# Strassen's method for the last chunk's gate and up products in a hybrid decoder layer

## What was changed

In the last chunk alone, two gate blocks and two up blocks (pair j of 11) are no longer four units. The K dimension is cut in two halves of 512, the 576 tokens in two of 288 and the output blocks of gate (and of up) in two blocks, and the 2x2 block product is made from seven products per pair, each 24 matmuls of 288 columns, in the order 1, 2, 6, 7, 5, 4, 3. The token sums are made once, from the normalised tokens, in place of the split of the chunk. Products 1, 2 and 4 load stored weight halves; for products 6, 7, 5 and 3, the original float32 quarters are loaded (`q_raw`), summed on VectorE, and split on ScalarE and VectorE. Two accumulators stay open over several products and are read midway; the four results are collected in SBUF (`res2`), and tanh, silu and the split of the gated result act on pairs. `PLAIN` counts the groups that use the old alternation of banks.

```diff
+PRODUCTS = [1, 2, 6, 7, 5, 4, 3]
+MADE_ORDER = [6, 7, 5, 3]
+PAIRS = KF // 2
+def fast_ffn_units():
+    out = []
+    for j in range(PAIRS):
+        out += [("s", j, p) for p in PRODUCTS]
+        if j >= 2 and j % 2 == 0:
+            b = j // 2 - 1
+            out += [("dn", b, i) for i in range(KM * len(FB[b]) // 8)]
+    b = len(FB) - 1
+    return out + [("dn", b, i) for i in range(KM * len(FB[b]) // 8)]
+FAST = fast_ffn_units()
...
+    if _u.kind == "s" and _u.w[2] == PRODUCTS[-1]:
+        _j = _u.w[1]
+        LATE[PART0[_n + 1]].append(("silu", _j))
+        LATE[PART0[_n + (5 if _j >= 2 and _j % 2 == 0 and _j < PAIRS - 1 else 2)]].append(("pair", _j))
...
+    beside("ple", 2, 4, "qload", 0)
+    beside("ple", 2, 12, "sums", 0, 0)
+    for p, i in ((15, 0), (17, 1), (18, 2), (19, 3), (20, 4), (21, 5)):
+        beside("ple", 2, p, "tokens", i)
+    beside("ffn", 3, 1, "sums", 0, 1)
+    for j in range(1, PAIRS):
+        BESIDE[PART0[S_UNIT[(j - 1, 4)]]].append(("qload", j))
+        BESIDE[PART0[S_UNIT[(j, 1)] - 1] + 1].append(("sums", j, 0))
+        BESIDE[PART0[S_UNIT[(j, 1)]] + 1].append(("sums", j, 1))
...
+        def pair_acc(j, other):
+            b = (j + 1 + PLAIN[GROUP[("dn", 3, 0, 0)]] + other) % 2
+            return ps[:, 4 + 2 * b:6 + 2 * b, 0:HW]
...
+                if UNITS[n].kind == "s":
+                    j, p = UNITS[n].w[1:]
+                    w = W_FF + FFN.index(("g", 2 * j + (p == 4)))
+                    cols_ = slice(KM * P // 2, KM * P) if p in (2, 4) else slice(0, KM * P // 2)
+                    for m in (w, w + 1):
+                        sp.wait_ge(w_out[SLOT[FIRST_USE[m]]], 32 * STORES[FIRST_USE[m]])
+                    for to, of, there in ((wh, whd, w_large), (wl, wld, w_small)):
+                        sp.dma_start(to[s][:].bitcast(f32).rearrange("p (u k) -> p u k", u=2),
+                                     of[w:w + 2, :, cols_].rearrange("u p k -> p u k")).then_inc(there[s], 16)
+                    return
...
+            def load_quarters(j):
+                if j == 0:
+                    t = NT + NS - 1
+                    sp.wait_ge(t_pv.sem, t_pv.at(t, 1))
+                    sp.wait_ge(v_um.sem, v_um.at(t, 2 * DB))
+                    sp.wait_ge(v_put.sem, v_put.at(t, 2 * LD))
+                    sp.wait_ge(s_out, 16 * NS)
+                    sp.wait_ge(last_out, 16)
+                for where, p in (("22", 5), ("21", 7), ("11", 6), ("12", 3)):
+                    if j:
+                        sp.wait_ge(m_lo, made_no(j - 1, p))
+                    if j and where == "11":
+                        sp.wait_ge(v_sum, 4 * j)
+                    w = W_FF + FFN.index(("g", 2 * j + (where[0] == "2")))
+                    n = (where[1] == "2") * KM * P // 2
+                    sp.dma_start(q_raw[where][:, :, :], A["w"][w:w + 2, :, n:n + KM * P // 2]
+                                 .rearrange("u p k -> p u k")).then_inc(q_in[where], 16)
...
+            def make(n):
+                j, p = UNITS[n].w[1:]
+                act.wait_ge(v_sum, 4 * j + SUM_NO[p])
+                act.wait_ge(gd, done(BEFORE[n]))
+                A_(wh[SLOT[n]][:], q_raw[SUM_AT[p]][:, :, :].rearrange("p u k -> p (u k)"), ACT.Copy).then_inc(m_hi, 1)
+            def part_copy(n, j, p):
+                if p in (1, 6, 7, 3):
+                    act.wait_ge(gd, done(n))
+                    if p == 1 and j >= 2:
+                        act.wait_ge(v_silu, 2 * (j - 1))
+                    if p == 1 and j == 1:
+                        act.wait_ge(y_out, 16 * KM * 3)
+                    m_, n_ = {1: (0, 0), 6: (1, 0), 7: (1, 1), 3: (0, 1)}[p]
+                    A_(res_quarter(j, m_, n_), pair_acc(j, p == 7), ACT.Copy).then_inc(a_part, 1)
+            def tanh_pair(j):
+                table(TANHS)
+                act.wait_ge(v_part, 3 * j + 3)
+                act.wait_ge(a_part, 4 * j + 4)
+                if j:
+                    act.wait_ge(v_gl, 3 * KF + j)
+                else:
+                    act.wait_ge(v_y, 3 * KM)
+                A_(tab[:, :, :], res2[j % 2][:, 0, :, :], ACT.Tanh, scale=0.5).then_inc(a_tanh, 1)
+            def late_pair(j):
+                act.wait_ge(v_silu, 2 * j + 2)
+                if j >= 2 and j < PAIRS - 1:
+                    act.wait_ge(gd, GROUP[("dn", 3, KM - 1, j // 2 - 1)] + 1)
+                hi, _, fs = fast_g(j)
+                A_(hi[:, fs, :], tab[:, :, :], ACT.Copy, scale=0.5).then_inc(a_gh, 1)
...
+            def token_sum(p):
+                i = NORMS.index("F3") * KM
+                if p in (1, 2, 3):
+                    act.wait_ge(v_nm, i + (4 if p == 1 else KM))
+                    if p == 1:
+                        act.wait_ge(gd, phase_done("out", 3))
+                    at = {1: (0, 0), 2: (1, 0), 3: (1, 1)}[p]
+                else:
+                    act.wait_ge(v_tok, {6: 3, 7: 2, 5: 1, 4: 4}[p])
+                    at = {6: (1, 1), 7: (0, 1), 5: (0, 0), 4: (1, 0)}[p]
+                if p == 5:
+                    act.wait_ge(gd, GROUP[("proj", 2, KM - 1)] + 1)
+                A_(tok[p][0][:, :, :], quarter(*at), ACT.Copy).then_inc(tok_hi, 1)
...
+            def make(n):
+                j, p = UNITS[n].w[1:]
+                s = SLOT[n]
+                dve.wait_ge(m_hi, made_no(j, p))
+                V.tensor_tensor(wl[s][:], q_raw[SUM_AT[p]][:, :, :].rearrange("p u k -> p (u k)"), wh[s][:].bitcast(f32),
+                                ALU.subtract).then_inc(m_lo, 1)
+            def weight_sums(j, late_):
+                q = {w: x[:, :, :] for w, x in q_raw.items()}
+                if late_:
+                    dve.wait_ge(q_in["12"], 16 * (j + 1))
+                    dve.wait_ge(v_sum, 4 * j + 3)
+                    V.tensor_tensor(q["12"], q["12"], q["11"], ALU.subtract).then_inc(v_sum, 1)
+                    return
+                dve.wait_ge(q_in["22"], 16 * (j + 1))
+                dve.wait_ge(q_in["21"], 16 * (j + 1))
+                V.tensor_tensor(q["22"], q["21"], q["22"], ALU.add).then_inc(v_sum, 1)
+                dve.wait_ge(q_in["11"], 16 * (j + 1))
+                dve.wait_ge(v_sum, 4 * j + 1)
+                V.tensor_tensor(q["21"], q["11"], q["21"], ALU.subtract).then_inc(v_sum, 1)
+                dve.wait_ge(v_sum, 4 * j + 2)
+                V.tensor_tensor(q["11"], q["22"], q["11"], ALU.subtract).then_inc(v_sum, 1)
+            def part_add(n, j, p):
+                if p in (2, 5, 4):
+                    dve.wait_ge(gd, done(n))
+                    m_, n_, seen = {2: (0, 0, 1), 5: (1, 1, 3), 4: (1, 0, 2)}[p]
+                    dve.wait_ge(a_part, 4 * j + seen)
+                    to = res_quarter(j, m_, n_)
+                    V.tensor_tensor(to, to, pair_acc(j, p != 5), ALU.add).then_inc(v_part, 1)
+            def silu_pair(j):
+                r_ = res2[j % 2]
+                dve.wait_ge(a_tanh, j + 1)
+                V.scalar_tensor_tensor(tab[:, :, :], tab[:, :, :], 1.0, r_[:, 0, :, :], ALU.add, ALU.mult
+                                       ).then_inc(v_silu, 1)
+                dve.wait_ge(v_silu, 2 * j + 1)
+                V.tensor_tensor(tab[:, :, :], tab[:, :, :], r_[:, 1, :, :], ALU.mult).then_inc(v_silu, 1)
+            def late_pair(j):
+                dve.wait_ge(a_gh, 3 * KF + j + 1)
+                hi, lo, fs = fast_g(j)
+                V.scalar_tensor_tensor(lo[:, fs, :], tab[:, :, :], 0.5, hi[:, fs, :].bitcast(f32), ALU.mult,
+                                       ALU.subtract).then_inc(v_gl, 1)
+            def token_sum(to, left, right, after):
+                dve.wait_ge(tok_lo, after[0])
+                if after[1]:
+                    dve.wait_ge(v_tok, after[1])
+                V.tensor_tensor(quarter(*to), quarter(*left), quarter(*right), ALU.subtract).then_inc(v_tok, 1)
+            def token_small(p, at):
+                dve.wait_ge(tok_hi, TOK_ORDER.index(p) + 1)
+                hi, lo = tok[p]
+                V.tensor_tensor(lo[:, :, :], quarter(*at), hi[:, :, :].bitcast(f32), ALU.subtract).then_inc(tok_lo, 1)
+            def tokens_step(i):
+                if i == 0:
+                    token_small(1, (0, 0))
+                elif i == 1:
+                    token_small(2, (1, 0))
+                elif i == 2:
+                    dve.wait_ge(v_nm, (NORMS.index("F3") + 1) * KM)
+                    token_sum((0, 0), (0, 1), (0, 0), (1, 0))
+                    token_sum((0, 1), (1, 1), (0, 1), (1, 1))
+                    token_small(3, (1, 1))
+                elif i == 3:
+                    token_sum((1, 1), (1, 1), (0, 0), (3, 2))
+                    dve.wait_ge(v_tok, 3)
+                    token_small(6, (1, 1))
+                elif i == 4:
+                    token_small(7, (0, 1))
+                    token_small(5, (0, 0))
+                else:
+                    token_sum((1, 0), (1, 0), (1, 1), (2, 3))
+                    token_small(4, (1, 0))
...
```

(88 more changed lines are left out.)

106 lines of the change are left out of this document (77 added, 29 removed).

## The program it belongs to

```python
h = x + rmsnorm(mix @ w_out, w_post_mix)
f = rmsnorm(h, w_pre_ffn)
f = (silu(f @ w_gate) * (f @ w_up)) @ w_down
h = h + rmsnorm(f, w_post_ffn)
h = h + sigmoid(h @ w_ple_gate) * (p @ w_ple_proj)
```

## Where the time went without the edit

| | |
|---|---|
| time, median of 3 | 2747.11 us (2742.9 to 2749.97) |
| span of the profiled execution | 2743.8 us |
| PE busy, share | 2681.6 us, 98% |
| PEld busy, share | 2245.5 us, 82% |
| DVE busy, share | 1233.3 us, 45% |
| ACT busy, share | 853.4 us, 31% |
| PE in the chain that ended last | 89% |
| bytes moved by DMA | 579.83 MB, mean 211 GB/s |

### Profiler output for the unedited kernel

How to read it: one execution, slowest core, us unless ns; L and a number is a source line. 1 busy time by engine, 2 the same in 40 slices (tenths; PEclk the granted TensorE clock), 3 DMA queues, 4 the chain that set the end, 5 groups by cost and what they waited for, 6 DMA issues and landing times.

```text
span 2743.8 us, 38814 instructions
## 1 busy us (share of the span) xinstructions
PE 2681.6 (98%) x15360; PEld 2245.5 (82%) x15360; DVE 1233.3 (45%) x2155; ACT 853.4 (31%) x1692; POOL 196.6 (7%) x384
## 2 busy tenths in 40 slices
PE   6999999999999999999999999999999999999998
PEld 4777777877787779987777787777787989999998
DVE  5455552655565673134432666344224561111234
ACT  4345532443434443122222343333122431000012
POOL 0032000111000000101110001121000000000000
PEclk9999999999999999999999999999999999999999
DMA  7865577877777696654444576444445575444453
GB/s 256 313 223 183 206 292 244 271 249 246 244 241 265 231 344 203 227 180 171 172 159 174 204 267 235 156 156 172 158 163 186 214 272 185 161 162 169 167 191 142
DMA packets 214308, 579.83 MB, mean 211 GB/s; under 512 B 25824, under 2 KB 64608, under 8 KB 213728
## 3 DMA queue, kind: packets, MB, share of 16 engines
q1 hardware_dynamic: 213488, 575.26, 59.8%
q0 software_dynamic: 640, 2.10, 0.2%
HBM read 430.80 MB, written 147.65 MB: 211 GB/s over the span
## 4 chain that ended last, share of the span: by engine, by line
PE 89%; DVE 5%; ACT 2%; DMA 2%; issue 1%; SPq 1%; POOL 0%; DVEq 0%; ACTq 0%; POOLq 0%
PE ps L2006 59%; PE ps L1923 20%; PE ps L2091 2%; PE ps L2111 1%; PE ps L2173 1%; PE ps L2211 1%; PE ps L2195 1%; PE ps L2200 1%; DMA wld<-wl 1%; DMA wh<-whd 1%; PE ps L2039 1%; DVE ssq L1574 1%; DVE wl L1522 0%; ACT wh L1142 0%; DVE mixF L1605 0%
## 5 line engine op out<-in xcount | busy, mean ns | idle before, releaser
L2006 PE MATMUL ps<-bh,wh 128*128 128x288 f32 (+1 forms) x1696 | 513.7, 346 | 1.8 <-ACT ta L1178 1.3
L2006 PE MATMUL ps<-bl,wh 128*128 128x288 f32 (+1 forms) x1696 | 508.7, 343 | 0.0
L2006 PE MATMUL ps<-bh,wl 128*128 128x288 f32 (+1 forms) x1696 | 508.6, 343 | 0.0
L2006 PEld LDWEIGHTS ps<-bh,wh 128*128 128x128 f32 x1696 | 295.5, 189 | 42.1 <-issue 6.3
L2006 PEld LDWEIGHTS ps<-bh,wl 128*128 128x128 f32 x1696 | 295.7, 189 | 35.8
L2006 PEld LDWEIGHTS ps<-bl,wh 128*128 128x128 f32 x1696 | 295.8, 189 | 33.5
L2006 PE MATMUL ps<-gh,wh 128*128 128x512 f32 (+1 forms) x880 | 289.7, 362 | 9.7 <-issue 4.8
L2006 PE MATMUL ps<-gl,wh 128*128 128x512 f32 (+1 forms) x880 | 284.8, 356 | 0.0
L2006 PE MATMUL ps<-gh,wl 128*128 128x512 f32 (+1 forms) x880 | 284.7, 356 | 0.0
L1536 DVE SCALAR_TENSOR_TENSOR tb<-ta,ps 128x512 f32<-128x512 f32 (+1 forms) x88 | 61.9, 704 | 388.8 <-ACT ta L1161 388.8
L1546 DVE TENSOR_TENSOR mixF<-mixF,ps 128x512 f32<-128x512 f32 (+1 forms) x160 | 112.1, 703 | 240.5 <-PE ps L2006 240.3
(11 more groups left out here) (212 smaller groups left out, 3897.2 us busy)
## 6 DMA issues: line engine op xcount, KB each, us to landing
wh<-whd SPq DMA_DIRECT2D x306, 512.0 KB, 3.7
wl<-wld SPq DMA_DIRECT2D x306, 512.0 KB, 4.6
w_raw<-in_w SPq DMA_DIRECT2D x102, 512.0 KB, 5.0
whd<-wh SPq DMA_DIRECT2D x102, 512.0 KB, 5.5
wld<-wl SPq DMA_DIRECT2D x102, 512.0 KB, 6.3
zt<-zd SPq DMA_DIRECT2D x16, 1024.0 KB, 7.7
zd<-zst SPq DMA_DIRECT2D x56, 256.0 KB, 5.0
res_m<-in_x SPq DMA_DIRECT2D x24, 256.0 KB, 6.3
```

Of the source, the lines that this page charges most:

```text
L2006: last = MM(out, ww[SLOT[n]][:, w_], xx[:, kk, r_], start=(j == 0 and x == 0), stop=(j == len(ks) - 1 and x == 2))
```

## A guess before measuring

The prediction took TensorE to bound the last chunk's feed-forward, busy for the whole window. Its terms summed as 2747 - 35 + 37 = 2749 us, so no change; it forecast 2748 us, range 2724 to 2768 us.

## Timing with the edit

The kernel now needs 1.5% more time.

| | before | changed |
|---|---|---|
| time, median | 2747.14 us (2742.9 to 2749.97) | 2787.72 us (2786.57 to 2788.55) |
| ratio | | 1.0150, interval 1.0135 to 1.0164 |
| span of the profiled execution | 2743.8 us | 2784.7 us |
| PE busy, matmuls | 2681.6 us, 15360 | 2669.9 us, 15096 |
| granted clock in the last chunk's feed-forward | 1.00 | 0.94 |

A forecast was written before the change was run, and what follows sets the result against it.

The forecast's parts named there:

- The saving, -35 us: Last chunk's feed-forward: 1848 matmuls replace 2112, 264 fewer at the same width, all on TensorE's path, -35 us.
- four to five us each, +27 in all: Six transitions straight from pair to pair: product 7 ready near 14.5 us, wanted at 9.6; 4 to 5 us each, +27.
- a chain of operations on ScalarE and VectorE: Between pairs: three sums end about 5 us in, then large part, tanh, silu, small parts, addition for product 7 near 14.5 us.
- Start, +4 us: First pair: token sums, eleven passes of 1.36 us instead of eight of 0.75, hold product 7, +4 us.
- Changes to and from down units, +6 us: Where pairs and down units meet: waits for both accumulator banks, +6 us.
- The rival in the prediction: Six transitions: quarters land late enough at higher traffic to cost 8 us each, about 2767 us; chance of slower 0.33.

## Afterwards

### Why the prediction was wrong

The forecast was 2748 us, between 2724 and 2768 us; the changed kernel took 2787.7 us, 40.6 us more than the kernel before. That has one main cause: the four float32 quarters of the next pair (2 MB) were requested between the stored halves of the next product 1 and those of the next product 2. In six of ten transitions between pairs TensorE stood 4.4 to 5.6 us at product 2, and then ran 3 to 6 us at half clock. With those four requests moved, and nothing else, the kernel took 2750.2 us instead of 2787.7; with the quarters not loaded after the first pair it took 2746.8.

- **The saving, -35 us: right.** 2904 matmuls at 132.8 ns instead of 3168. A version with the same seven products, the requests moved, narrower waits for accumulators and a reordered start took 2730.9 us, 16 us under the kernel before, though its stage still loses 22 us to waits and slow matmuls.
- **"four to five us each, +27 in all" at the six transitions: right in size by luck, wrong in place.** Measured 30.2 us in six stops. The prediction let the quarters' late landing hold product 7 through a chain of operations on ScalarE and VectorE. It saw that they land behind 1 MB of stored halves, and did not ask what stands behind them: the halves of product 2, which TensorE wants sooner than anything that chain makes. The chain itself was well reckoned. In the transition at 2388.9 us the three sums ended 6.0 us into the pair (forecast 5), and VectorE came to the addition that product 7 waits for 14.5 us in (forecast 13.8). TensorE by then was too late to notice: it had lost 5.6 us at product 2 and more at half clock, and in the whole stage it waited 0.3 us for such additions. With the quarters one product later still, product 6 waited 5.6 to 6.8 us and product 7 up to 2.4, and the time rose to 2799.9 us. Without the quarters the additions hold TensorE 7.6 us in all.
- **The step that failed: the sum had no term for the clock.** It priced a wait at its own length, and all matmuls at 132.8 ns, the rate of a stretch in which TensorE never rests (753 matmuls in 100 us at a clock of 1.00). In the changed kernel the granted clock is 0.50 (1.2 GHz) behind each long stop, and TensorE was busy 26 us beyond the full rate, 14 of them behind the six stops. With 36 matmuls put into each stop the clock behind it stayed at 1.00, and 11 us of the 26 went, by the profiled executions. The median fell by 3.2 us alone: the added matmuls lasted 4 us longer than the idle time taken away, and in that profile the stage began 5 us later, which isn't explained. Without the quarters TensorE's busy time fell by 15.8 us for the same matmuls. The Trainium skill describes it in "TensorE: Matmul & The Clock Gate", section "HAM oscillation — how this bites in real kernels": waits for transfers put the array back on the slow clock again and again. This trace agrees, with 0.50 behind each of the six.
- **Start, +4 us: too small, and in another place.** The forecast had token sums holding product 7 of the first pair. Measured were 7.5 us ahead of product 1, and the half clock behind it. The first product writes the accumulator emptied last, and ScalarE, whose turn it was to empty it, stood at a token sum that VectorE had not made.
- **Changes to and from down units, +6 us: too small.** Measured 12.4 us (0.9, three of 2.2 to 2.3, five of 0.9). They were waits for an accumulator that is not written next. Narrowing them gave back 12.3 us, about half of it as faster matmuls, since other waits took the place of some.
- **The rival in the prediction** (transitions of 8 us through late quarters, 2767 us) went the right way, and its 8 us each is near the 7 to 8 us that a stop and its half clock cost together. It priced the wait alone, and it too had no clock in it.

Put together: of the 39 us between the sum (2749 us) and the measured time, slower matmuls are 26 us, the changes to and from down units 6, the start 3.5, the six stops 3 and small waits 3, together 42. From these, 3.3 us are to be taken off, by which the first wait of the stage began earlier than the stage had before.

### What to carry to other kernels

When a change replaces arithmetic with extra loads, write down for each transition what is requested, in the order of the queue, and who waits for the last of it; the same 2 MB cost 41 us or 3, by where they stood (2787.7 and 2750.2 us against 2746.8 without them). Too early is no better than too late: with two quarters asked for ahead of the stored halves of product 4, the kernel took 2786.8 us. A stop of TensorE of 5 us costs 7 to 8 where the clock halves behind it, so a saving won in many short pieces is lost in a few stops. Wait for the accumulator that is written next, not for both.

### What was not expected of the hardware

The clock can fall after TensorE has started again, so the first matmuls behind a wait do not show it. With the quarters spread over four products, the first two matmuls behind a wait of 3.64 us took 0.50 us together, as at full clock, and those behind a wait of 3.17 us took 0.82 us, as at half clock. Windows behind the 3.64 us wait show the clock falling about a microsecond later, after which it stayed at 0.50 for some 3 us:

```profile
2498.80:2499.80 1.00, 0.98 (x7) 1.00 (x8) 0.00 (x0) 0.00 (x0) 0.00 (x0) 1.00 1.02 412
2499.80:2500.80 1.00, 1.00 (x7) 1.00 (x6) 0.00 (x0) 0.00 (x0) 0.00 (x0) 0.60 1.00 401
2500.80:2501.80 1.00, 1.00 (x6) 1.00 (x5) 0.00 (x0) 0.00 (x0) 0.00 (x0) 0.50 1.03 397
```

Nor is it told by the length of a stop alone. In the changed kernel two waits of 2.24 us were followed by 0.50 and one of 2.28 us was not; in the version with the spread requests and the narrower waits one of 2.94 us was not. Every wait of 3.05 us or more in this stage, in all the versions, was. What decides among the shorter ones isn't settled here.
